# Matrix-memory mixer: gate products in four column groups, queries and keys in two banks, a head's outputs behind the next head's weights

**Profile.** How to read it: one execution, slowest core, us unless ns; L and a number is a source line. 1 busy time by engine, 2 the same in 40 slices (tenths; PEclk the granted TensorE clock), 3 DMA queues, 4 the chain that set the end, 5 groups by cost and what they waited for, 6 DMA issues and landing times. The chain is left out here.

```text
span 2664.0 us, 46835 instructions
## 1 busy us (share of the span) xinstructions
PE 2514.7 (94%) x19463; PEld 2386.3 (90%) x19463; DVE 1756.9 (66%) x2265; ACT 1173.9 (44%) x1425; POOL 90.1 (3%) x166
## 2 busy tenths in 40 slices
PE   8999997999999999899998999999997899998998
PEld 5999996899899988899986999889996799977998
DVE  3776696777687765555576755777566565677654
ACT  3334742433433554343355533655344543446433
POOL 1000000000000000000000000010000000000000
PEclk8999997999999999999999999999998899999999
DMA  6786552488588551345532454334552155433552
GB/s 256 267 278 228 207 206 103 170 295 278 202 306 282 181 184 48 114 168 181 185 126 95 174 189 178 139 111 174 189 189 80 64 189 186 145 142 111 180 184 94
DMA packets 75129, 471.51 MB, mean 177 GB/s; under 512 B 8584, under 2 KB 8968, under 8 KB 26376
## 3 DMA queue, kind: packets, MB, share of 16 engines
q1 hardware_dynamic: 56000, 400.79, 42.1%
q0 software_dynamic: 18432, 67.12, 7.4%
q10 hardware_dynamic: 584, 2.02, 0.2%
HBM read 468.84 MB, written 1.05 MB: 176 GB/s over the span
## 5 line engine op out<-in xcount | busy, mean ns | idle before, releaser
L1153 DVE TENSOR_TENSOR w_lo<-w_raw,w_hi 128x2048 fp32r<-128x2048 f32 x371 | 850.2, 2293 | 429.2 <-ACT w_hi L586 427.9
L586 ACT ACTIVATE w_hi<-w_raw 128x2048 fp32r<-128x2048 f32 x371 | 707.7, 1911 | 577.8 <-PE bank L1994 559.5
L1992 PE MATMUL bank<-h_hi,w_hi 128*128 128x256 f32 x3376 | 953.4, 282 | 1.1 <-DVE w_lo L1153 0.9
L1994 PE MATMUL bank<-h_hi,w_lo 128*128 128x256 f32 x3376 | 944.3, 280 | 0.0
L1993 PE MATMUL bank<-h_lo,w_hi 128*128 128x256 f32 x3376 | 944.0, 280 | 0.0
L1992 PEld LDWEIGHTS bank<-h_hi,w_hi 128*128 128x128 f32 x3376 | 635.1, 188 | 7.2 <-issue 6.4
L1993 PEld LDWEIGHTS bank<-h_lo,w_hi 128*128 128x128 f32 x3376 | 634.8, 188 | 3.0 <-issue 2.8
L1994 PEld LDWEIGHTS bank<-h_hi,w_lo 128*128 128x128 f32 x3376 | 635.4, 188 | 0.0
L1992 PE MATMUL bank<-d_hi,w_hi 128*128 128x256 f32 x1920 | 548.3, 286 | 24.8 <-DVE d_lo L1446 13.3
L1994 PE MATMUL bank<-d_hi,w_lo 128*128 128x256 f32 x1920 | 541.8, 282 | 0.0
L1993 PE MATMUL bank<-d_lo,w_hi 128*128 128x256 f32 x1920 | 541.8, 282 | 0.0
(11 more groups left out here) (375 smaller groups left out, 2440.1 us busy)
## 6 DMA issues: line engine op xcount, KB each, us to landing
w_raw<-in_ws SPq DMA_DIRECT2D x371, 1024.0 KB, 4.8
ada_wbuf<-in_ada POOLq DMA_DIRECT2D x128, 512.0 KB, 5.1
ARENA<-in_first SPq DMA_DIRECT2D x8, 1024.0 KB, 16.0
work<-in_x SPq DMA_DIRECT2D x1, 1024.0 KB, 16.6
ARENA<-in_wax ACTq DMA_DIRECT2D x1, 1024.0 KB, 4.7
out_y<-ARENA SPq DMA_DIRECT2D x2, 512.0 KB, 2.6
ARENA<-in_wg ACTq DMA_DIRECT2D x1, 768.0 KB
c_rows<-in_c SPq DMA_DIRECT2D x1, 512.0 KB, 24.4
```

The source lines that it names most:

```text
L586: act.activation(w_hi[:, slot, :], w_raw[:, slot, :], ACT.Copy).then_inc(hi_ready, 1)
L1153: dve.tensor_tensor(w_lo[:, s, :], w_raw[:, s, :], w_hi[:, s, :].bitcast(F32), ALU.subtract).then_inc(lo_ready, 1)
L1992: pe.matmul(o, whi, xhi, start=start, stop=False, skip_group_check=True)
L1994: return pe.matmul(o, wlo, xhi, start=False, stop=stop, skip_group_check=True)
```

**Old kernel.**

- time, median of 3 runs: 2658.59 us (2656.4 to 2660.25)
- time of the profiled execution: 2665.78 us
- its span: 2664.0 us
- TensorE (PE) busy: 2514.7 us, 94%
- VectorE (DVE) busy: 1756.9 us, 66%
- ScalarE (ACT) busy: 1173.9 us, 44%
- stretch from the gate products to the second down-projection part, 953 to 1110 us: granted clock 1.00 up to 1010 us, 0.96 from 1010 to 1095 us, 0.92 from 1095 to 1110 us

**Computes.**

```python
def head_layer_norm(h, g):
    mu = jnp.mean(h, axis=-1, keepdims=True)
    hc = h - mu
    var = jnp.mean(hc * hc, axis=-1, keepdims=True)
    return hc * lax.rsqrt(var + EPS) * g.astype(jnp.float32)

def mlstm_block(h, w_up, conv_w, conv_b, wq, wk, wv, w_gates, b_gates, norm_g, skip, w_down):
    bsz, seq, _ = h.shape
    f32 = jnp.float32
    xm, z = jnp.split(h @ w_up, 2, axis=-1)
    xc = jax.nn.silu(causal_conv(xm, conv_w, conv_b))
    q = block_diag_linear(xc, wq)
    k = block_diag_linear(xc, wk)
    v = block_diag_linear(xm, wv)
    gates = (q @ w_gates[:MLSTM_WIDTH] + k @ w_gates[MLSTM_WIDTH:2 * MLSTM_WIDTH]
             + v @ w_gates[2 * MLSTM_WIDTH:] + b_gates).astype(f32).transpose(0, 2, 1)
    i_pre = gates[:, :MLSTM_HEADS]
    f_pre = gates[:, MLSTM_HEADS:]

    def heads(t):
        return t.astype(f32).reshape(bsz, seq, MLSTM_HEADS, MLSTM_HEADDIM).transpose(0, 2, 1, 3)

    hh = mlstm_chunkwise(heads(q), heads(k), heads(v), i_pre, f_pre)
    hh = head_layer_norm(hh.transpose(0, 2, 1, 3), norm_g.reshape(MLSTM_HEADS, MLSTM_HEADDIM))
    hh = hh.reshape(bsz, seq, MLSTM_WIDTH) + skip.astype(f32) * xc.astype(f32)
    return (hh * jax.nn.silu(z.astype(f32))).astype(h.dtype) @ w_down

# the recurrence, per head and chunk
        log_d = jnp.where(causal, bcum[..., :, None] - bcum[..., None, :] + i_c[..., None, :], -jnp.inf)
        ...
        s_mat = jnp.einsum('bhtd,bhsd->bhts', q_c, k_c) * jnp.exp(log_d - m[..., None])
        num = w_inter[..., None] * jnp.einsum('bhtd,bhdv->bhtv', q_c, c_st) + jnp.einsum('bhts,bhsv->bhtv', s_mat, v_c)
        den = w_inter * jnp.einsum('bhtd,bhd->bht', q_c, n_st) + jnp.sum(s_mat, axis=-1)
        h_out = num / jnp.maximum(jnp.abs(den), jnp.exp(-m))[..., None]
```

**Change tried.** The gate products no longer write rows 0 to 35 one after the other; the 32 products take turns over four groups of 32 output partitions, and one more product with a 0/1 matrix (`gate_pick`) adds the groups after ScalarE has copied them out. The activation of the last convolved pair moves ahead of z's. `cols` moves behind the fourth z projection. The tiles of queries and keys take PS[0] and PS[1] in turn. The variance of every head goes to the MISC bank. On VectorE, `outputs(k-1)` moves from step e into step b of head k, behind its weights; the two first splits of the down-projection move behind the last head's step c, and `outputs(3)` from part 2 to part 3. The last head's numerator waits for one projection fewer.

```diff
--- before.py
+++ after.py
@@ -94,8 +94,8 @@
 
 def mlstm_sequence():
 
-    seq = [("xm", n) for n in range(8)] + [("z", 0), ("gates", 0), ("z", 1), ("rows", 0), ("z", 2), ("cols", 0),
-                                           ("z", 3), ("a", 0)]
+    seq = [("xm", n) for n in range(8)] + [("z", 0), ("gates", 0), ("z", 1), ("rows", 0), ("z", 2), ("z", 3), ("cols", 0),
+                                           ("a", 0)]
     for h in range(MH):
         seq += [("b", h), ("z", 4 + h), ("c", h)]
         seq += [("a", h + 1), ("e", h)] if h + 1 < MH else []
@@ -206,6 +206,7 @@
         ident = sb("ident", [P, P])
         ones = sb("ones", [P, P])
         eps_c = sb("eps_c", [P, 1])
+        gate_pick = sb("gate_pick", [P, 36])
         sub_mark = sb("sub_mark", [P, 1])
         scrap = sb("scrap", [P, 1])
         causal = sb("causal", [P, 384])
@@ -350,6 +351,7 @@
                                         "rows_act", "rows_dve", "columns", "qk", "qk_copied", "v_copied", "scores",
                                         "rows_spread", "exponent", "decay", "weights", "den", "num", "den_read",
                                         "h", "mean", "centred", "squares", "var", "rstd", "y"))
+        m_parts, m_parted = sem("mlstm_gate_parts"), sem("mlstm_gate_parts_copied")
         small_loaded = sem("small_loaded")
         rope_chain = sem("rope_chain")
         rope_ready = sem("rope_ready")
@@ -413,7 +415,8 @@
         ZS = arena(8240, 16, T)
         QK = arena(12336, 4, 2 * T)
         VH = arena(14384, TB, 512)
-        GE = arena(14384, 32, 36)
+        GE = arena(14384, 32, 32)
+        gate_parts = arena(15408, T)
         BD = arena(15664, 4, 3, P)
         c_col = arena(17328, 8)
         b_gate = arena(17336, 2)
@@ -1014,7 +1017,7 @@
                     act.wait_ge(m_var, k + 1)
                     if k:
                         act.wait_ge(m_y, k)
-                    src = (MISC[:, T:2 * T] if k == MH - 1 else PS[1][:, 0:T])
+                    src = MISC[:, T:2 * T]
                     link(act.activation(lnb[:, :], src, ACT.Ln, bias=eps_c[:, 0:1], scale=1.0 / 512))
                     chained()
                     act.activation(rstd[:, :], lnb[:, :], ACT.Exp, scale=-0.5).then_inc(m_rs, 1)
@@ -1033,6 +1036,8 @@
                             conv_silu(k - 1)
                     elif step == "z":
                         hi_ahead(n0 + k + 10)
+                        if k == 0:
+                            conv_silu(7)
                         act.wait_ge(piece_used, n0 + k + 9)
                         z = ZS[:, 2 * k:2 * k + 2, :]
                         if k in (4, 6):
@@ -1046,12 +1051,13 @@
                             logs_and_exps()
                         else:
                             act.activation(z, io(n0 + 8 + k), ACT.Silu).then_inc(proj_ready, 1)
-                        if k == 0:
-                            conv_silu(7)
+                    elif step == "gates":
+                        act.wait_ge(m_parts, 1)
+                        act.activation(gate_parts, MISC[:, 0:T], ACT.Copy).then_inc(m_parted, 1)
                     elif step == "rows":
                         act.wait_ge(m_gates, 1)
-                        act.activation(f_row, MISC[32:32 + MH, 0:T], ACT.Copy)
-                        act.activation(i_row, MISC[0:MH, 0:T], ACT.Copy).then_inc(m_rows, 1)
+                        act.activation(f_row, MISC[32:32 + MH, T:2 * T], ACT.Copy)
+                        act.activation(i_row, MISC[0:MH, T:2 * T], ACT.Copy).then_inc(m_rows, 1)
                         logs_and_exps()
                         act.wait_ge(m_rowd, 1)
                         link(act.activation(ln_row, f_row, ACT.Abs))
@@ -1070,7 +1076,7 @@
                             act.wait_ge(m_s, k)
                         for t in range(4):
                             act.wait_ge(m_qk, 4 * k + t + 1)
-                            act.activation(QK[:, t, :], PS[0][:, :], ACT.Copy).then_inc(m_qks, 1)
+                            act.activation(QK[:, t, :], PS[t % 2][:, :], ACT.Copy).then_inc(m_qks, 1)
                             if t % 2:
                                 if k:
                                     act.wait_ge(m_num, k)
@@ -1342,7 +1348,7 @@
                 lo_ahead(n + 2)
                 lo_ahead(n + 3)
                 ada_open(st)
-                folds = [0, 1, 2, 3] if st["key"] == ("ffn", 2) and ("mlstm", 0) in stages else []
+                folds = [0, 1, 2, 3, 4] if st["key"] == ("ffn", 2) and ("mlstm", 0) in stages else []
                 rb = rstd[:, :].unsqueeze(1).broadcast_to([P, 2, T])
 
                 def gate_weights():
@@ -1363,10 +1369,16 @@
                         dve.tensor_tensor(WG[:, :, 0:8], WG[:, :, 0:8], WG[:, :, 8:16], ALU.add).then_inc(m_folded, 1)
                     elif part == 3:
                         dve.wait_ge(m_folded, 3)
-                        for g, c in ((0, 0), (4, 32)):
-                            dve.tensor_tensor(GE[:, 0:16, c:c + 4], WG[:, 0:16, g:g + 4], WG[:, 16:32, g:g + 4], ALU.add)
-                            ins = dve.tensor_copy(GE[:, 16:32, c:c + 4], WG[:, 32:48, g:g + 4])
-                        ins.then_inc(m_ge, 1)
+                        dve.tensor_tensor(GE[:, 0:16, 0:8], WG[:, 0:16, 0:8], WG[:, 16:32, 0:8], ALU.add)
+                        dve.tensor_copy(GE[:, 16:32, 0:8], WG[:, 32:48, 0:8]).then_inc(m_ge, 1)
+                    elif part == 4:
+                        dve.memset(gate_pick[:, :], 0.0).then_inc(m_folded, 1)
+                        for g in range(4):
+                            dve.wait_ge(m_folded, 4 + g)
+                            for row, c in ((0, 32 * g), (32, 32 * g + 4)):
+                                o = gate_pick[:, row:row + 4]
+                                ins = dve.tensor_tensor(o, o, ident[:, c:c + 4], ALU.add)
+                            ins.then_inc(m_folded, 1)
 
                 def scaled_gate(c, bank, g):
                     if second:
@@ -1837,10 +1849,6 @@
                         if t % 4 < 3:
                             link(ins)
                     ins.then_inc(m_y, 1)
-                    if k == MH - 2:
-                        dve.wait_ge(m_y, k + 1)
-                        for c in range(2):
-                            split_pair(st, c, xm_in[:, 2 * c:2 * c + 2, :], False)
 
                 for step, k in mlstm_sequence():
                     if step == "xm":
@@ -1892,6 +1900,8 @@
                                                  op0=ALU.mult, op1=ALU.mult).then_inc(m_w, 1)
                         if k + 1 < MH:
                             block_diagonals(4 * k + 4, 4)
+                        if k:
+                            outputs(k - 1)
                     elif step == "c":
                         dve.wait_ge(m_den, k + 1)
                         den = MISC[:, 0:T] if k == MH - 1 else PS[1][:, 0:T]
@@ -1906,14 +1916,15 @@
                             dve.tensor_tensor(xm_in[:, 4 * k + 2 * x:4 * k + 2 * x + 2, :],
                                               bank[:, :].rearrange("p (t n) -> p t n", t=2), rb,
                                               ALU.mult).then_inc(m_hh, 1)
-                    elif step == "e":
-                        outputs(k)
+                        if k == MH - 1:
+                            for c in range(2):
+                                split_pair(st, c, xm_in[:, 2 * c:2 * c + 2, :], False)
                 for c in range(PARTS["mlstm"]):
                     if c >= 2:
                         dve.wait_ge(m_y, c // 2 + 1)
                         split_pair(st, c, xm_in[:, 2 * c:2 * c + 2, :], False)
                     lo_ahead(n0 + 16 + c + 2)
-                    if c == 2:
+                    if c == 3:
                         outputs(MH - 1)
                     ada_slot()
                 finish_update(st)
@@ -2433,7 +2444,9 @@
                 sum_squares(st["sq"])
 
                 def variance(k):
-                    dst = MISC[:, T:2 * T] if k == MH - 1 else PS[1][:, 0:T]
+                    dst = MISC[:, T:2 * T]
+                    if k < MH - 1:
+                        pe.wait_ge(m_hh, 2 * k + 2)
                     for t, buf in enumerate((gate_f, gate_f, hid_f, hid_f)):
                         if t % 2 == 0:
                             pe.wait_ge(m_sq, 2 * k + t // 2 + 1)
@@ -2453,10 +2466,17 @@
                     elif step == "gates":
                         pe.wait_ge(m_ge, 1)
                         pe.wait_ge(m_xc, 8)
-                        for t in range(16):
-                            pe.matmul(MISC[0:36, 0:T], GE[:, t, :], XC[:, t, :], start=(t == 0), stop=False)
-                            last = pe.matmul(MISC[0:36, 0:T], GE[:, 16 + t, :], xm_in[:, t, :], start=False, stop=(t == 15))
-                        last.then_inc(m_gates, 1)
+                        for n in range(8):
+                            for g in range(4):
```

(24 more changed lines are left out.)

**Effect.** The edit hardly moved the run time (-0.48%).

The changed kernel took 2650.61 us (median of 7 runs, 2647.12 to 2653.75), the kernel before, run beside it, 2663.49 us. The ratio is 0.9952 with a 95% interval of 0.9938 to 0.9966: 12.8 us less. The profiled execution took 2652.52 us, with a span of 2650.8 us.

A forecast was written before the change was run, and what follows sets the result against it. The prediction took TensorE to set the pace where the change acts. Its terms, 8.1 + 0.4 + 3.4 + 0.6 + 2.4 + 3.5 = 18.4 us, less 2.4 us for clock, gave 16 us: 2642.5 us, range 2634 to 2651 us.

The forecast's parts named there:

- neighbouring groups overlap by one pass only, 6.9 us: Gate products: about 6.9 us instead of 13.8, plus 0.45 us for summing; with 1.6 us of waiting gone, 8.1 us saved.
- the moved transposes give 0.4 us: Transposes of the gate columns, moved behind the fourth z projection: 0.4 us saved.
- the second bank gives 3.4 us in heads 0 and 1 and 0.6 us in heads 2 and 3: Queries and keys: waits of 6.4 us go; 3.4 us counted in heads 0 and 1, 0.6 us in heads 2 and 3.
- 2.4 us net at the last head, less 2.4 us for a low clock: Last head: 2.4 us saved net of TensorE's idling for splits; 2.4 us taken off for low clock before the down-projection.
- with the last outputs one part later, the 3.5 us for d_lo go: Down-projection: with the last head's outputs one part later, TensorE's 3.5 us wait for d_lo goes.

**Why the gain was 12.8 us: a larger gain in the gate products, and VectorE's order that gave nothing.**

The forecast was 2642.5 us against 2658.6 us, 16 us faster. Measured were 12.8 us (ratio 0.9952, 0.9938 to 0.9966), so the direction held, and the size roughly. The time itself, 2650.61 us, lies only 0.4 us inside the upper end of the range, partly because the kernel before took 4.9 us more in the comparison (2663.49 us) than the forecast started from. The sum did not hold: several terms missed, and their errors largely cancelled. That the total came so near is luck in part. In the traces the stretch from the gate products to the next block's down-projection became 11.5 us shorter.

**The main cause is the four column groups.** With the gate products alone put back into one group, the kernel took 1.0002 of the time before (0.9991 to 1.0014). In the trace 32 products take 3.59 us instead of 13.94 us at the same width, and 1.6 us of waiting ahead of them went with the earlier activation; the product that sums the groups costs 0.55 us. Net 11.4 us of TensorE's time, on an engine that is 94% busy; what the other edits gave and cost comes out near nothing.

**Step "neighbouring groups overlap by one pass only, 6.9 us": wrong.** The products ran four abreast: the trace has them start in fours within 0.02 us, and they took 3.59 us, 3.9 times as fast as one after the other. The forecast put 8.1 us on gates and wait together; it was 11.4 us. With the same four groups in another order, all eight products of a group in a row, they took 11.44 us: what overlaps are neighbours in different groups, so the order is part of the gain.
The Trainium skill, in "TensorE: Matmul & The Clock Gate", Part 3 on packing small matmuls, says that products whose outputs lie in different column groups run concurrently in the array, and gives 2.38 times for three groups of 32 columns. The trace here agrees on the concurrency and shows 3.9 times for four.

**Step "the moved transposes give 0.4 us": about nothing.** TensorE no longer waits 1.3 us for the transposed row, but now waits 1.6 us for ScalarE's copy of the columns, ahead of head 0's queries. From the projection behind the gates to those queries it is 19.41 us instead of 18.85, and 0.55 us of that is the summing product.

**Step "the second bank gives 3.4 us in heads 0 and 1 and 0.6 us in heads 2 and 3": too much in the first, too little in the second.** The second bank lets TensorE write the next tile of queries and keys while ScalarE still copies the last. Head 0 lost 0.4 us, because its granted clock was 0.79 on average in that stretch, with TensorE's 1.6 us of waiting just ahead; in the kernel with VectorE's old order (wait 1.2 us) it was at full clock and 1.2 us faster than before. Head 1 gained 1.4 us, heads 2 and 3 together 1.3 us. The reason given for the small gain in heads 2 and 3 was right: the outputs stand ahead of the denominator on VectorE, and TensorE waits 1.6 us for it in each head. With VectorE's order put back, two banks against one are worth 6.96 us in the four heads and 7 us in the time (ratios 0.9933 and 0.9961, with intervals that just touch). In the changed kernel the four heads gained 2.2 us. So the new order, and head 0's clock, cancel most of what the second bank gives.

**Step "2.4 us net at the last head, less 2.4 us for a low clock", nothing in sum: 1.6 us.** Waiting for one projection fewer and having the weights earlier saved 2.9 us up to part 0 of the down-projection (7.87 + 8.61 us became 5.77 + 7.82 us). The splits behind the last results left TensorE 4.4 us without work, and part 0 then ran at a granted clock of 0.80 and took 7.12 us instead of 5.85. The shorter wait of the last numerator is the good part: with VectorE's order put back and this wait kept short, the last head's step c took 4.96 us up to part 0 where it had taken 8.61; no run undid this edit alone. With the splits moved ahead of the last head's denominator the idle time was gone, and part 0 began 3.2 us behind the start of that step instead of 7.8.

**Step "with the last outputs one part later, the 3.5 us for d_lo go": wrong, and the largest miss.** d_lo is the low half of the input of a down-projection part, which VectorE splits off. The wait for it moved from part 3 to part 4 and grew to 4.3 us. The chain is the same, one part later: at the end of part 2 (1084.88 us) a slot for weights comes free, ScalarE fills it, VectorE waits 3.12 us for that and converts its share, then come 4.5 us of outputs, and only behind them the split that part 4 needs. From the end of the part that frees the slot to the start of the part that waits it is 10.36 us after (1084.88 to 1095.24) and 10.37 us before (1096.51 to 1106.88), and one part of 5.7 us covers only half of it. The forecast took that split to be ready in time once the outputs stand one part later; it names none of the work that stands in VectorE's queue between the freed slot and that split. The first product of the part that waits, before (part 3) and after (part 4):

```profile
1106.88 0.39 PE L1992 MATMUL bank<-d_hi,w_hi 128*128 128x256 f32 x1 [3.50 <-DVE d_lo L1446]
1095.24 0.58 PE L2003 MATMUL bank<-d_hi,w_hi 128*128 128x256 f32 x1 [4.31 <-DVE d_lo L1458]
```

Timeline of VectorE after the change:

```profile
1087.32 2.29 DVE L1159 TENSOR_TENSOR w_lo<-w_raw,w_hi 128x2048 fp32r<-128x2048 f32 x1 [3.12 <-ACT w_hi L589]
1089.53 1.67 DVE L1835 SCALAR_TENSOR_TENSOR ARENA<-ARENA,cols,rstd 128x256 f32<-128x256 f32 x4
1091.12 1.66 DVE L1841 SCALAR_TENSOR_TENSOR ARENA<-ARENA,cols 128x256 f32<-128x256 f32 x4
1092.70 1.42 DVE L1848 TENSOR_TENSOR ARENA<-ARENA 128x256 f32<-128x256 f32 x4
1094.04 0.42 DVE L1456 CAST d_hi<-ARENA 128x512 fp32r<-128x512 f32 x1
1094.49 0.69 DVE L1458 TENSOR_TENSOR d_lo<-ARENA,d_hi 128x512 fp32r<-128x512 f32 x1
```

TensorE starts part 4 at 1095.24 us and takes 8.49 us up to part 5, at a partly low clock (0.88 over parts 4 to 7), where a part at full clock takes 5.7 us and the part behind the wait of before took 7.29 us. From the end of part 0 to the last down product it took 1.9 us more than before, where the forecast had 3.5 us less. With the last variance ahead of part 0, and these outputs in VectorE's idle time there, the wait fell to 1.0 us; the time of that kernel, ratio 0.9949 (0.9933 to 0.9966), can't be told from the changed kernel's.

**Not in the forecast:** 1.8 us more from the last down product to the next block's first projection, at a granted clock of 0.81 where it had been 1.00. The waits there are the same (1.2 us). In four of the six other variants of the changed kernel this start took 9.7 to 10.1 us too, at about 0.80; in two it took 8.3 and 8.4 us at 1.00. No run isolates why the clock was low in that place.

**VectorE's new order as a whole gave nothing.** With only that undone, the same stretch of the trace took 192.4 us instead of 201.8 (1.7 us of the difference from head 0's clock), and the time was 0.9933 instead of 0.9952 of the time before. The intervals overlap, so in the time this is only likely; the waits that come and go in the trace are plain.

**What to carry to other kernels.**

Where products need only 32 output rows, put neighbours in program order into different groups of 32 output partitions and sum the groups with one more product: the order matters as much as the groups, since the same four groups with neighbours in one group saved 2.5 us instead of 10.35. Before work moves to another place in an in-order queue, walk that queue again with every wait for a weight piece in it: what stands behind the moved work decides, here the denominator and the next split. And price a new idle time of TensorE with the slower matmuls behind it.

**What the hardware showed that was not expected.**

Four column groups in fp32, where each product is two records with a weight load each, ran 3.9 times as fast as one group: 3.59 us against 13.94 us. With the eight products of each group in a row it was 11.44 us, so overlap reached only across each change of group, about 0.8 us each: there four records of one group started beside four of the next.

The price of an idle time differed between profiles of nearly the same code. Ahead of head 0 TensorE waited 1.6 us in the changed kernel and in four of its six variants. In the changed kernel and two of those four, head 0 then took 10.6 us from its queries to its spread rows, with a clock of 0.79 in the changed kernel; in the variant with the eight products of each group in a row, the same work took 8.9 us at 1.00. So the length of the wait does not tell which one comes out. What does was not tried.
